# Expert weights of a two-layer hybrid block: gate and up loaded, awaited and released by halves of K

## The chip, the cores and the metric

The kernel runs on one core of a Trainium2 chip. The metric is device time in microseconds (us) for one execution of the whole program; the median of several runs is compared.

## What is computed

The reference is a two-layer transformer block for one sequence of 256 tokens of width 1024, in fp32. Layer 0 mixes tokens by sliding-window and compressed sparse attention, layer 1 by latent attention; each mixer is followed by a residual and a layer norm, then a mixture of experts, then a residual and a layer norm. The change lies in the mixture:

```python
s = sigmoid(xf @ router_w)                       # 256 tokens, 64 experts
...                                              # 4 of 8 groups, then top 6 experts per token
for each expert e, tokens tok routed to it, weights w:
    h = silu(xf[tok] @ w_gate[e]) * (xf[tok] @ w_up[e])     # (n, 1024) @ (1024, 256), twice
    routed[tok] += (h @ w_down[e]) * w                       # (n, 256) @ (256, 1024)
shared = (silu(xf @ sh_gate) * (xf @ sh_up)) @ sh_down
return routed + shared
```

Each expert has three matrices of 1 MiB. Both layers have 64 experts of their own, and the kernel goes through all of them.

## The kernel before

**Experts in pairs.** Each expert gets a capacity of 64 token slots in a pass (CAP, line 55). Two experts form a pair, and their slots fill 128 rows of PSUM. Eight experts form a group: its tokens are gathered into `xg` in one go (`pe_gather`, line 623), and its four pairs j = 0 to 3 follow. There are 8 groups, so 32 pairs per layer; p is a pair's number, i its group.

**Steps of a pair on TensorE** (`pe_experts`, `group`). `pe_gate_up` (line 660) makes gate and up in PSUM bank 2 over the 8 chunks c of K = 1024, for the two experts e in turn. ScalarE applies silu (line 1008), VectorE multiplies (line 1393), TensorE turns the result (`pe_turn`, line 692) and `pe_down` (line 680) makes the output of 1024 columns. ScalarE and VectorE copy that out as a high and a low part (lines 1001 and 1402), and `pe_combine` (line 706) adds them to the tokens' sums one pair later, in two turns around `pe_turn`. During pair 3 of a group the gather for the next group runs as well. The shared expert's products for the second block of tokens stand ahead of pair 12 (line 559, group 3), its down products ahead of pair 20 (line 586, group 5).

**Where the weights lie.** `ring` has four slots of 24 KB per partition. Slots 0 and 1 hold the even pair, 2 and 3 the odd one. In a slot lie gate, up and down, 8 KB each per partition: partition p has the rows 8p to 8p+7 of gate and of up (K is split as k = 8 p + c), each matrix in one run of 8 KB, in HBM and in the slot alike, and the rows 2p and 2p+1 of down.

**Who loads them.** SyncE issues all loads, in program order, on one queue. The first four experts are loaded ahead of the phase (`load_expert`). `refills` (lines 347 to 356) is a hardware loop over rounds of two pairs: it waits until the pair's product of line 660 is done (`gu_pe`, one count per expert), issues gate and up of the two experts four ahead (four transfers of 1 MiB, line 324), waits until the pair's product of line 680 is done (`down_pe`), and issues their down matrices (two transfers, line 327). A slot's gate and up part thus comes free as a whole.

**Who waits for them.** `pe_gate_up` begins with a wait per expert for all of gate and up (`gu{k}_in`, 32 per turn of a slot), then for the gathered tokens and for bank 2. `pe_down` waits per expert for the down matrix (`dn{k}_in`). ScalarE's silu waits for both counts of `gu_pe`. Pair 0 of a layer is `first`: it waits at each chunk c for the gathered chunk.

**Behind the phase of layer 0** SyncE loads the norm's weights, and, when pair 30 is done, layer 1's input matrix into the ring (line 405), which line 865 uses.

Of the kernel before, what the change touches and what calls it, by code (L numbers as in the profile page):

```python
# [72 lines left out]
def constants():  # L73
# [25 lines left out]
    for tc in range(TC):  # L99
# [7 lines left out]
BOTH = dict(  # L107
    ln_mix_in=32, ln_ffn_in=32, wout_in=16, shared_in=32, shdown_in=16, router_in=32, moec_in=16, qk_pe=6, qk_act=6, score_pe=12,
    max_dve=24, exp_act=12, ptr_pe=12, ptr_act=12, pv_pe=12, o_dve=4, norm_dve=12, out_pe=2, lnmix_dve=2, lnffn_dve=2,
    logit_pe=1, sig_act=1, gate_dve=1, sgu_pe=2, ssilu_act=2, sh_dve=2, sht_pe=2, sht_act=2, sdown_pe=2,  # L110
    rank_pe=1, rank_dve=1, blank_pool=1, table_dve=1, groups_dve=1, acc_pe=2, xt_pe=8, xt_act=6, xt_dve=2)
EACH = ["pick_dve", "slots_pe", "gates_dve", "gather_pe", "xhi_act", "xlo_dve", "xg_act", "xg_dve",
        "gu_pe", "silu_act", "h_dve", "spread_dve", "ht_pe", "ht_act", "down_pe", "ya_act", "yd_dve", "half_pe", "comb_pe"] + [f"{part}{k}_in" for part in ("gu", "dn") for k in range(NSLOT)]
SEMS = (
    ["const_in", "x_in", "cmpw_in", "small1_in"]
    + [f"win_in{c}" for c in range(4)]
# [11 lines left out]
def bass_hybrid_block(nc, x, w_in0, sinks, pe_k, ck1, ck2, pe_v, cv1, cv2, w_out0, w_in1, q_norm,  # L128
# [3 lines left out]
    with ctx:  # L132
# [196 lines left out]
        def one(w, L, e):  # L329
            return w[L, bass.ds(e, 1)].rearrange("a k n -> (a k) n")  # L330

        def expert_gate_up(sp, L, k, e):
            load_gate_up(sp, slot[k], one(e_gate, L, e), one(e_up, L, e), sem[f"gu{k}_in{L}"])

        def expert_down(sp, L, k, e):
            load_down(sp, slot[k], one(e_down, L, e), sem[f"dn{k}_in{L}"])

        def load_expert(sp, L, k, e):
            expert_gate_up(sp, L, k, e)
# [7 lines left out]
        def refills(sp, L):  # L347
            n_rounds = pass_groups(sp) * GP // NPAIR
            with sp.Fori(0, n_rounds - 1) as i:
                for j in range(NPAIR):  # L350
                    sp.wait_ge(sem[f"gu_pe{L}"], (i * NPAIR + j + 1) * 2)
                    for k in (2 * j, 2 * j + 1):
                        expert_gate_up(sp, L, k, ((i + 1) * NSLOT + k) % NE)
                    sp.wait_ge(sem[f"down_pe{L}"], (i * NPAIR + j + 1) * 2)
                    for k in (2 * j, 2 * j + 1):
                        expert_down(sp, L, k, ((i + 1) * NSLOT + k) % NE)
# [284 lines left out]
        def pe_gate_up(pe, L, i, j):  # L641

            p, turn = i * GP + j, i * (GP // NPAIR) + j // NPAIR
            for e in range(2):
                pe.wait_ge(sem[f"gu{j % NPAIR * 2 + e}_in{L}"], (turn + 1) * 32)
            first = isinstance(p, int) and p == 0
            if j == 0 and not first:
                pe.wait_ge(sem[f"xg_act{L}"], (i + 1) * 4)
                pe.wait_ge(sem[f"xg_dve{L}"], (i + 1) * 4)
            if first:  # L650
                pe.wait_ge(sem["sh_dve"], TC * L + 1)
            else:
                pe.wait_ge(sem[f"h_dve{L}"], p)
            if shared_step(i, j, SHARED_UP):
                pe.wait_ge(sem["sh_dve"], TC * L + 2)
            for c in range(KC):
                if first:
                    pe.wait_ge(sem[f"{'xg_dve' if c % 2 else 'xg_act'}{L}"], c // 2 + 1)
                for e in range(2):
                    mm = pe.matmul(BANK[2][CAP * e:CAP * e + CAP, :], xg[:, c, 2 * j + e, :],  # L660
                                   expert(slot[j % NPAIR * 2 + e])[0][:, c], start=c == 0, stop=c == KC - 1)
                    if c == KC - 1:
                        mm.then_inc(sem[f"gu_pe{L}"], 1)

        def pe_down(pe, L, i, j, last):

            p, turn = i * GP + j, i * (GP // NPAIR) + j // NPAIR
            pe.wait_ge(sem[f"ht_act{L}"], p + 1)
            for e in range(2):
                pe.wait_ge(sem[f"dn{j % NPAIR * 2 + e}_in{L}"], (turn + 1) * 16)  # L670
            if j == GP - 1 and not last:
                pe.wait_ge(sem[f"xg_act{L}"], (i + 2) * 4)
                pe.wait_ge(sem[f"xg_dve{L}"], (i + 2) * 4)
            elif not isinstance(p, int) or p:
                pe.wait_ge(sem[f"ya_act{L}"], p)
                pe.wait_ge(sem[f"yd_dve{L}"], p)
            for half in range(2):
                for c in range(2):
                    for e in range(2):
                        mm = pe.matmul(PS[0][CAP * e:CAP * e + CAP, half * 512:(half + 1) * 512], ht[:, c, CAP * e:CAP * e + CAP],  # L680
                                       expert(slot[j % NPAIR * 2 + e])[1][:, c, half * 512:(half + 1) * 512], start=c == 0, stop=c == 1)
                        if half and c:
                            mm.then_inc(sem[f"down_pe{L}"], 1)
# [293 lines left out]
        def act_moe(act, L):  # L977
# [24 lines left out]

            def silu(p):

                act.wait_ge(sem[f"gu_pe{L}"], (p + 1) * 2)
                if not isinstance(p, int) or p:
                    act.wait_ge(sem[f"h_dve{L}"], p)
                nc.scalar.activation(sg, BANK[2][:, 0:DE], ACT.Silu).then_inc(sem[f"silu_act{L}"], 1)  # L1008
# [600 lines left out]
```

## Time and profile before

| | |
|---|---|
| median of 3 runs | 1361.3 us (1356.18, 1361.3, 1366.25) |
| the profiled execution | 1367.81 us |
| its span, first to last instruction | 1366.0 us |
| mean granted TensorE clock | 0.952 of full |
| TensorE matmul busy | 1248.0 us (91%) |
| VectorE, ScalarE busy | 366.1, 254.9 us |
| read from HBM | 442.59 MB, 325 GB/s over the span |

Line numbers (L660) are those of the kernel before. PE is TensorE's matmuls, PEld its weight loads, DVE is VectorE, ACT ScalarE, POOL GpSimd, SPq the queue of SyncE. Busy time of pipelined matmuls is modelled, so a busy PE isn't PE at its peak. A row in order of time gives start, length, engine, line, operation, output and inputs, and in brackets the engine's idle time before it with what ended it; "issue" means that nothing which the profile shows ended it. PEclk is the granted clock, 1.00 for 2.4 GHz. The two expert phases run from about 214 to 690 us and from 870 to 1345 us.

### The profile page before, as it was taken

To read this page: it belongs to the slowest core of one execution; us is meant where nothing else is said; L and a number is where in the kernel's file an instruction comes from. 1 tells how busy PE (TensorE), PEld (TensorE's weight loads), DVE (VectorE), ACT (ScalarE), POOL (GpSimd) and SP (SyncE) were. 2 spreads that over 40 slices of the span, in tenths; PEclk is the share of its full clock that TensorE was granted. 3 is DMA by queue.
4 is the path that set the end of the run, shared out by engine and by line. 5 is a ranking of instruction groups with operands and counts; after the bars stand their busy time and mean duration, and the time that the engine had idled before them with its cause. 6 is when DMAs were issued, how large, how long until landed. Compare 5 with 4: busy or idle time off the path is not lost.

```text
span 1366.0 us, 15840 instructions
## 1 busy us (share of the span) xinstructions
PE 1248.0 (91%) x6183; PEld 570.7 (42%) x6183; DVE 366.1 (27%) x751; ACT 254.9 (19%) x532; POOL 16.0 (1%) x22
## 2 busy tenths in 40 slices
PE   7988988999999999999968898899999999999994
PEld 3556553434343443434334564443434343343431
DVE  0376362212121221212132255421211121121213
ACT  0025321211111111211112632111111121111110
POOL 0000010000000000000000001000000000000000
PEclk9976889999999999999989988999999999999997
DMA  9542044999989999999972604399999899999992
GB/s 334 190 191 87 1 193 196 421 421 421 422 346 424 421 421 399 421 420 422 423 284 93 275 1 165 145 421 422 420 422 412 356 421 421 396 421 421 421 421 106
DMA packets 67579, 444.52 MB, mean 325 GB/s; under 512 B 7616, under 2 KB 11968, under 8 KB 16192
## 3 DMA queue, kind: packets, MB, share of 16 engines
q1 hardware_dynamic: 67520, 443.66, 79.2%
q8 instruction: 45, 0.74, 0.2%
q14 instruction: 14, 0.11, 0.0%
HBM read 442.59 MB, written 1.05 MB: 325 GB/s over the span
## 4 chain that ended last, share of the span: by engine, by line
PE 84%; DVE 7%; ACT 5%; issue 3%; DMA 1%; POOL 0%; POOLq 0%; DVEq 0%; SPq 0%
PE psum L660 33%; PE psum L680 17%; PE psum L623 5%; PE psum L772 4%; PE psum L531 4%; PE psum L706 4%; PE psum L559 2%; PE psum L692 2%; DVE room L1393 2%; PE psum L865 2%; PE psum L476 1%; ACT room L1008 1%; PE psum L891 1%; ACT arena L994 1%; PE psum L636 1%
## 5 line engine op out<-in xcount | busy, mean ns | idle before, releaser
L660 PE MATMUL psum<-ring,arena 128*64 128x512 f32 x2048 | 458.5, 600 | 12.4 <-issue 12.4
L660 PEld LDWEIGHTS psum<-ring,arena 128*64 128x64 f32 x2048 | 159.1, 138 | 300.5 <-issue 300.2
L680 PE MATMUL psum<-ring,room 128*64 128x512 f32 x1024 | 233.8, 598 | 4.1 <-ACT room L1015 1.8
L1402 DVE TENSOR_TENSOR y_low<-psum,y_high 128x1024 fp32r<-128x1024 f32 x64 | 78.4, 1224 | 354.2 <-ACT y_high L1001 354.2
L1393 DVE SCALAR_TENSOR_TENSOR room<-room,arena,psum 128x256 f32<-128x256 f32 x64 | 30.7, 480 | 370.9 <-ACT room L1008 370.9
L680 PEld LDWEIGHTS psum<-ring,room 128*64 128x64 f32 x1024 | 72.3, 136 | 133.7 <-issue 116.9
L1001 ACT CAST y_high<-psum 128x1024 fp32r<-128x1024 f32 x64 | 64.8, 1012 | 252.6 <-PE psum L680 252.6
L1008 ACT ACTIVATE room<-psum 128x256 f32<-128x256 f32 x64 | 24.6, 384 | 417.2 <-PE psum L660 417.2
L623 PE MATMUL psum<-onehot,x_high 128*128 128x256 f32 x256 | 76.6, 326 | 9.7 <-ACT arena L994 3.2
L706 PE MATMUL psum<-y_high,spread 32*128 32x512 f32 x512 | 65.0, 497 | 5.0 <-issue 4.9
L623 PE MATMUL psum<-onehot,x_low 128*128 128x256 f32 x256 | 66.3, 284 | 0.0
L623 PEld LDWEIGHTS psum<-onehot,x_high 128*128 128x128 f32 x256 | 48.2, 188 | 26.0 <-ACT arena L994 13.6
L772 PE MATMUL psum<-ring,room 128*128 128x512 f32 x128 | 58.0, 614 | 0.8 <-issue 0.8
L1384 DVE COPY arena<-psum 128x512 f32<-128x512 f32 x64 | 44.2, 691 | 43.6 <-PE psum L623 43.6
L706 PE MATMUL psum<-y_low,spread 32*128 32x512 f32 x512 | 51.8, 392 | 0.0
L994 ACT COPY arena<-psum 128x512 f32<-128x512 f32 x64 | 37.5, 586 | 62.4 <-PE psum L623 62.4
L706 PEld LDWEIGHTS psum<-y_high,spread 32*128 32x128 f32 x512 | 24.5, 181 | 58.7 <-issue 55.5
L692 PE MATMUL psum<-cst,room 128*128 128x128 f32 x128 | 27.3, 295 | 23.5 <-DVE room L1393 23.5
L623 PEld LDWEIGHTS psum<-onehot,x_low 128*128 128x128 f32 x256 | 48.5, 189 | 0.0
L772 PEld LDWEIGHTS psum<-ring,room 128*128 128x128 f32 x128 | 25.1, 198 | 31.8 <-issue 30.6
L1015 ACT COPY room<-psum 128x256 f32<-128x256 f32 x64 | 23.8, 372 | 73.1 <-PE psum L692 73.1
L692 PEld LDWEIGHTS psum<-cst,room 128*128 128x128 f32 x128 | 12.8, 140 | 51.6 <-issue 31.5
(219 smaller groups left out, 910.3 us busy)
## 6 DMA issues: line engine op xcount, KB each, us to landing
ring<-in_expert_w_gate SPq DMA_DIRECT2D x128, 1024.0 KB, 13.1
ring<-in_expert_w_up SPq DMA_DIRECT2D x128, 1024.0 KB, 15.2
ring<-in_expert_w_down SPq DMA_DIRECT2D x128, 1024.0 KB, 15.1
ring<-in_swa_nsa_w_in SPq DMA_DIRECT2D x8, 1036.0 KB, 16.0
room<-in_swa_nsa_w_out SPq DMA_DIRECT2D x1, 4096.0 KB, 18.1
room<-in_mla_w_out SPq DMA_DIRECT2D x1, 4096.0 KB, 15.5
ring<-in_mla_w_in SPq DMA_DIRECT2D x1, 2688.0 KB, 15.8
ring<-in_mla_w_uq SPq DMA_DIRECT2D x1, 2304.0 KB, 8.4
```

The source lines that it names most:

```text
L531: mm = pe.matmul(OUT[tc][:, half * 512:(half + 1) * 512], attot[L][:, c, tc * P:(tc + 1) * P], wout[:, c, half * 512:(half + 1) * 512], st ...
L623: mm = pe.matmul(got[:, :, tc, :], part[:, tc, c, :], onehot[:, tc, :, tc, :], start=part is xhi, stop=part is xlo)
L660: mm = pe.matmul(BANK[2][CAP * e:CAP * e + CAP, :], xg[:, c, 2 * j + e, :], expert(slot[j % NPAIR * 2 + e])[0][:, c], start=c == 0, stop=c ...
L680: mm = pe.matmul(PS[0][CAP * e:CAP * e + CAP, half * 512:(half + 1) * 512], ht[:, c, CAP * e:CAP * e + CAP], expert(slot[j % NPAIR * 2 + e ...
L692: mm = pe.transpose(BANK[3][:, c * P:(c + 1) * P], hh[:, c, :], ident)
L706: mm = pe.matmul(ACC[tc][:, half * 512:(half + 1) * 512], spread[rows, j, tc * P:(tc + 1) * P], part[rows, half * 512:(half + 1) * 512], s ...
L772: return pe.matmul(BANK[2 * n + tc], xcol[:, c, tc * P:(tc + 1) * P], win0[:, c, n * 512:(n + 1) * 512], start=c == 0, stop=c == KC - 1)
L994: nc.scalar.copy(xg[:, c, :, :], v(BANK[0], e=GE, s=CAP)).then_inc(sem[f"xg_act{L}"], 1)
L1001: nc.scalar.copy(yhi, PS[0][:, :]).then_inc(sem[f"ya_act{L}"], 1)
L1384: V.tensor_copy(xg[:, c, :, :], v(BANK[1], e=GE, s=CAP)).then_inc(sem[f"xg_dve{L}"], 1)
L1393: V.scalar_tensor_tensor(hh, byc(sg), gslot[:, j, 0:1], byc(BANK[2][:, DE:2 * DE]), ALU.mult, ALU.mult).then_inc(sem[f"h_dve{L}"], 1)
L1402: V.tensor_tensor(ylo, PS[0][:, :], yhi.bitcast(F32), ALU.subtract).then_inc(sem[f"yd_dve{L}"], 1)
```

## The change

Gate and up of an expert are each loaded in two transfers, by halves of K: chunks c = 0 to 3 (half a) and c = 4 to 7 (half b). A half is a run of 4 KB per partition, and one transfer is 512 KB. The halves have semaphores of their own, shared by the two experts of a pair (`gua`, `gub`, 64 per turn); the down matrices of a pair now share one as well. The product waits for half a at c = 0 and for half b at c = 4. It counts `gu_pe` at c = 3 and at c = 7, four counts per pair, and `refills` issues half a of both experts after the first two and half b after all four. The waits for the gathered tokens, for bank 2 and for the shared expert now stand ahead of the wait for weights. An unused semaphore, `sdown_pe`, goes.

```diff
 BOTH = dict(
     ln_mix_in=32, ln_ffn_in=32, wout_in=16, shared_in=32, shdown_in=16, router_in=32, moec_in=16, qk_pe=6, qk_act=6, score_pe=12,
     max_dve=24, exp_act=12, ptr_pe=12, ptr_act=12, pv_pe=12, o_dve=4, norm_dve=12, out_pe=2, lnmix_dve=2, lnffn_dve=2,
-    logit_pe=1, sig_act=1, gate_dve=1, sgu_pe=2, ssilu_act=2, sh_dve=2, sht_pe=2, sht_act=2, sdown_pe=2,
+    logit_pe=1, sig_act=1, gate_dve=1, sgu_pe=2, ssilu_act=2, sh_dve=2, sht_pe=2, sht_act=2,
     rank_pe=1, rank_dve=1, blank_pool=1, table_dve=1, groups_dve=1, acc_pe=2, xt_pe=8, xt_act=6, xt_dve=2)
 EACH = ["pick_dve", "slots_pe", "gates_dve", "gather_pe", "xhi_act", "xlo_dve", "xg_act", "xg_dve",
-        "gu_pe", "silu_act", "h_dve", "spread_dve", "ht_pe", "ht_act", "down_pe", "ya_act", "yd_dve", "half_pe", "comb_pe"] + [f"{part}{k}_in" for part in ("gu", "dn") for k in range(NSLOT)]
+        "gu_pe", "silu_act", "h_dve", "spread_dve", "ht_pe", "ht_act", "down_pe", "ya_act", "yd_dve", "half_pe", "comb_pe"] + [f"{part}{k}_in" for part in ("gua", "gub", "dn") for k in range(NPAIR)]
 SEMS = (
     ["const_in", "x_in", "cmpw_in", "small1_in"]
     + [f"win_in{c}" for c in range(4)]
@@ -329,11 +329,19 @@
         def one(w, L, e):
             return w[L, bass.ds(e, 1)].rearrange("a k n -> (a k) n")
 
+        def expert_half(sp, L, k, e, half):
+            for i, w in enumerate((e_gate, e_up)):
+                at, n = i * KC * DE, KC // 2 * DE
+                sp.dma_start(slot[k][:, at + half * n:at + (half + 1) * n],
+                             one(w, L, e).rearrange("(p c) f -> p (c f)", c=KC)[:, half * n:(half + 1) * n])\
+                  .then_inc(sem[f"gu{'ab'[half]}{k // 2}_in{L}"], 16)
+
         def expert_gate_up(sp, L, k, e):
-            load_gate_up(sp, slot[k], one(e_gate, L, e), one(e_up, L, e), sem[f"gu{k}_in{L}"])
+            for half in range(2):
+                expert_half(sp, L, k, e, half)
 
         def expert_down(sp, L, k, e):
-            load_down(sp, slot[k], one(e_down, L, e), sem[f"dn{k}_in{L}"])
+            load_down(sp, slot[k], one(e_down, L, e), sem[f"dn{k // 2}_in{L}"])
 
         def load_expert(sp, L, k, e):
             expert_gate_up(sp, L, k, e)
@@ -348,9 +356,10 @@
             n_rounds = pass_groups(sp) * GP // NPAIR
             with sp.Fori(0, n_rounds - 1) as i:
                 for j in range(NPAIR):
-                    sp.wait_ge(sem[f"gu_pe{L}"], (i * NPAIR + j + 1) * 2)
-                    for k in (2 * j, 2 * j + 1):
-                        expert_gate_up(sp, L, k, ((i + 1) * NSLOT + k) % NE)
+                    for half in range(2):
+                        sp.wait_ge(sem[f"gu_pe{L}"], (i * NPAIR + j) * 4 + 2 * half + 2)
+                        for k in (2 * j, 2 * j + 1):
+                            expert_half(sp, L, k, ((i + 1) * NSLOT + k) % NE, half)
                     sp.wait_ge(sem[f"down_pe{L}"], (i * NPAIR + j + 1) * 2)
                     for k in (2 * j, 2 * j + 1):
                         expert_down(sp, L, k, ((i + 1) * NSLOT + k) % NE)
@@ -641,8 +650,6 @@
         def pe_gate_up(pe, L, i, j):
 
             p, turn = i * GP + j, i * (GP // NPAIR) + j // NPAIR
-            for e in range(2):
-                pe.wait_ge(sem[f"gu{j % NPAIR * 2 + e}_in{L}"], (turn + 1) * 32)
             first = isinstance(p, int) and p == 0
             if j == 0 and not first:
                 pe.wait_ge(sem[f"xg_act{L}"], (i + 1) * 4)
@@ -654,20 +661,21 @@
             if shared_step(i, j, SHARED_UP):
                 pe.wait_ge(sem["sh_dve"], TC * L + 2)
             for c in range(KC):
+                if c % 4 == 0:
+                    pe.wait_ge(sem[f"gu{'ab'[c // 4]}{j % NPAIR}_in{L}"], (turn + 1) * 64)
                 if first:
                     pe.wait_ge(sem[f"{'xg_dve' if c % 2 else 'xg_act'}{L}"], c // 2 + 1)
                 for e in range(2):
                     mm = pe.matmul(BANK[2][CAP * e:CAP * e + CAP, :], xg[:, c, 2 * j + e, :],
                                    expert(slot[j % NPAIR * 2 + e])[0][:, c], start=c == 0, stop=c == KC - 1)
-                    if c == KC - 1:
+                    if c % 4 == 3:
                         mm.then_inc(sem[f"gu_pe{L}"], 1)
 
         def pe_down(pe, L, i, j, last):
 
             p, turn = i * GP + j, i * (GP // NPAIR) + j // NPAIR
             pe.wait_ge(sem[f"ht_act{L}"], p + 1)
-            for e in range(2):
-                pe.wait_ge(sem[f"dn{j % NPAIR * 2 + e}_in{L}"], (turn + 1) * 16)
+            pe.wait_ge(sem[f"dn{j % NPAIR}_in{L}"], (turn + 1) * 32)
             if j == GP - 1 and not last:
                 pe.wait_ge(sem[f"xg_act{L}"], (i + 2) * 4)
                 pe.wait_ge(sem[f"xg_dve{L}"], (i + 2) * 4)
@@ -1002,7 +1010,7 @@
 
             def silu(p):
 
-                act.wait_ge(sem[f"gu_pe{L}"], (p + 1) * 2)
+                act.wait_ge(sem[f"gu_pe{L}"], (p + 1) * 4)
                 if not isinstance(p, int) or p:
                     act.wait_ge(sem[f"h_dve{L}"], p)
                 nc.scalar.activation(sg, BANK[2][:, 0:DE], ACT.Silu).then_inc(sem[f"silu_act{L}"], 1)
```

## Rows read from the trace of the kernel before

**Rows 1.** The page: busy engines, then the DMA line in 40 slices.

```profile
PE 1248.0 (91%) x6183; PEld 570.7 (42%) x6183; DVE 366.1 (27%) x751; ACT 254.9 (19%) x532; POOL 16.0 (1%) x22
...
DMA  9542044999989999999972604399999899999992
```

**Rows 2.** The page, DMA issues: one of the three expert matrices (the others alike).

```profile
ring<-in_expert_w_gate SPq DMA_DIRECT2D x128, 1024.0 KB, 13.1
```

**Rows 3.** Windows of two clock stretches and of the DMA stream; the header names the columns.

```profile
core 0: us, PE busy (x) PEld busy (x) DVE busy (x) ACT busy (x) POOL busy (x), PEclk, DMA share, GB/s
...
676.00:680.00 4.00, 3.29 (x12) 1.32 (x14) 1.04 (x1) 0.00 (x0) 0.00 (x0) 0.74 1.00 415
...
224.00:300.00 76.00, 73.78 (x402) 28.77 (x400) 14.98 (x26) 12.20 (x20) 0.00 (x0) 1.00 1.01 422
...
400.00:410.00 10.00, 8.37 (x40) 2.71 (x42) 1.41 (x4) 1.40 (x4) 0.00 (x0) 1.00 0.44 163
...
525.00:535.00 10.00, 9.50 (x56) 3.23 (x54) 1.41 (x4) 1.32 (x3) 0.00 (x0) 1.00 0.86 340
...
1057.00:1067.00 10.00, 8.37 (x42) 2.72 (x40) 1.41 (x4) 0.76 (x2) 0.00 (x0) 1.00 0.46 159
...
1178.00:1190.00 12.00, 11.50 (x64) 3.87 (x62) 1.42 (x4) 0.94 (x3) 0.00 (x0) 1.00 0.87 347
```

**Rows 4.** TensorE in order of time, layer 0: two group starts with no stop between.

```profile
399.89 7.09 PE L660 MATMUL psum<-ring,arena 128*64 128x512 f32 x32
...
409.03 3.65 PE L680 MATMUL psum<-ring,room 128*64 128x512 f32 x16 [0.46 <-ACT room L1015]
...
456.72 7.04 PE L660 MATMUL psum<-ring,arena 128*64 128x512 f32 x32
```

**Rows 5.** Stops ahead of line 660: first layer 0, then layer 1.

```profile
  issue: 6.0, 7
...
  issue: 6.4, 7
```

**Rows 6.** TensorE in order of time: gate and up products that began after a stop.

```profile
369.90 8.78 PE L660 MATMUL psum<-ring,arena 128*64 128x512 f32 x32 [1.98 <-issue]
...
676.71 8.78 PE L660 MATMUL psum<-ring,arena 128*64 128x512 f32 x32 [1.99 <-issue]
...
1150.80 7.09 PE L660 MATMUL psum<-ring,arena 128*64 128x512 f32 x32 [0.92 <-issue]
...
1332.28 8.78 PE L660 MATMUL psum<-ring,arena 128*64 128x512 f32 x32 [1.99 <-issue]
```

**Rows 7.** SyncE's queue: first refill of layer 0 (four gate and up issues), then of layer 1.

```profile
221.78 0.35 SPq L324 DMA_DIRECT2D ring<-in_expert_w_gate  x1
...
223.28 0.59 SPq L324 DMA_DIRECT2D ring<-in_expert_w_up  x1
...
876.95 0.34 SPq L324 DMA_DIRECT2D ring<-in_expert_w_gate  x1
```

**Rows 8.** Windows in which transfers in rows of 4 KB ran alone or nearly so.

```profile
4.00:6.00 2.00, 0.00 (x0) 0.00 (x0) 0.00 (x0) 0.00 (x0) 0.00 (x0) 1.00 1.02 391
...
42.00:52.00 10.00, 10.00 (x25) 4.37 (x24) 0.69 (x1) 1.17 (x2) 0.00 (x0) 1.00 1.03 410
...
712.00:722.00 10.00, 9.17 (x39) 5.77 (x38) 2.01 (x5) 2.04 (x6) 0.70 (x1) 1.00 1.00 407
```

**Rows 9.** The page, DMA issues: the matrix that moves from 42 to 52 us.

```profile
room<-in_swa_nsa_w_out SPq DMA_DIRECT2D x1, 4096.0 KB, 18.1
```

**Rows 10.** TensorE in order of time: pair 0, with a wait at every chunk, and pair 1.

```profile
214.39 7.09 PE L660 MATMUL psum<-ring,arena 128*64 128x512 f32 x32
...
227.02 7.04 PE L660 MATMUL psum<-ring,arena 128*64 128x512 f32 x32
```

**Rows 11.** SyncE and TensorE: load of the next layer's input matrix, and its first product.

```profile
674.76 0.33 SPq L405 DMA_DIRECT2D ring<-in_mla_w_in  x1
...
704.04 2.93 PE L865 MATMUL psum<-ring,room 128*128 128x512 f32 x3 [0.68 <-ACT room L932]
```

## The prediction

> **What bounds the kernel now.** I read the page's totals first. TensorE is busy 91% of the span, but the DMA line stands at 9 in nearly every slice of the two expert phases (8th to 20th and 27th to 39th) [rows 1]. So both have to be asked, and which of them waits for the other. The expert weights come as matrices of 1 MiB, three per expert [rows 2], six for the pair of experts of one step. Where the stream runs full it moves 422 GB/s (224 to 300 us) [rows 3]; I use 421. A pair's 6 MiB = 6.29 MB then take 14.94 us: 9.96 for gate and up (4.19 MB), 4.98 for down. TensorE's demand is read from two group starts with no stop between, at 399.89 and 456.72: 56.83 us for four pairs, 14.2 us a pair [rows 4]. The DMA stream is 5% slower than the products, and the products of a pair can't begin before its weights are there. So the phase is bound by the loads wherever the slack runs out, and by TensorE just after the steps that carry extra products (shared expert), where the slack comes back.
>
> Next, TensorE in order of time, for rows of line 660 with idle time before them. There are 14 such stops, 7 in each layer, 6.0 and 6.4 us together [rows 5]; "issue" as releaser means that no engine of the profile released them, and I take them to be load waits, since the landing of gate and up is the one wait left there. The last of each layer is 1.99 us, and the four of nearly 2 us are each followed by a product of 8.78 us where the others take 7.09 or 7.04 [rows 4, 6]: 1.69 us more. That is the clock: after the stop at 676.71 the granted clock of 676 to 680 us is 0.74, part of it at 1.2 GHz and part at 2.4 [rows 3]. The stop of 0.92 us is followed by 7.09, so it cost no clock [rows 6]. All that late loads cost TensorE is 12.4 + 4 x 1.69 = 19.2 us (of the four, two are shown for layer 0, one for layer 1; the fourth is like them). That is the ceiling of what this change can give back there.
>
> The windows also show where the stream runs dry: 163 and 340 GB/s in 400 to 410 and 525 to 535 us, which against 421 is 6.1 + 1.9 = 8.0 us lost; in layer 1, 6.2 + 2.1 = 8.3 us [rows 3]. Both places are behind the shared expert's products: TensorE is late there, no slot is free, and nothing can be issued.
>
> **The change, part by part.** *Release by halves.* The first half of gate and up is free after half of the product, 3.5 us earlier. SyncE's first refill is issued at 221.78 in layer 0 and 876.95 in layer 1 [rows 7], with the stream idle before. Both move 3.5 us forward, to 218.3 and 873.4. At the dry places the stream also gets work 3.5 us earlier, and more: it is further behind TensorE by then. In layer 0 the refills issued before pair 12 fill it until about 218.3 + 1 + 12 x 15.3 (below) = 403 us, while pair 12, which starts at 399.89 less the 3.7 us of stop and slow clock at 369.90 (smaller stops left aside), frees its first half at 399.7. I take the dry time as gone.
>
> *Wait by halves.* A product may start when half a has landed and needs half b only 3.5 us later. Where half b is last, 3.5 us of product stand behind it instead of 7.0, and after a long stop 8.8.
>
> *Rows of 4 KB instead of 8.* This is the price. The trace of before has rows of 4 KB in other loads: 410 GB/s in 42 to 52 us, 407 in 712 to 722, and 391 in 4 to 6 [rows 8]. The first is one matrix of 4 MiB [rows 9], the second its like in layer 1, the third is mostly x in a short window. The bounds for gate and up are therefore 391 and 421. I take 408, from the two long windows: 10.28 us for gate and up, 15.26 a pair. The Trainium skill ("DMA: Bandwidth & Descriptors", "Why small descriptors are slow") says that each packet costs about 3 cycles beside its 32-byte beats. By that, halving 8 KB would cost (128 + 3) / (128 + 1.5), an estimate of 1.2%, and 416 GB/s; the rows say 3%, and I go by the rows.
>
> *More issues.* SyncE issues eight transfers for gate and up per pair instead of four, at (223.28 - 221.78) / 3 = 0.5 us each [rows 7]. Four take 2.0 us and feed the stream for 5.1, so it stays ahead. Behind them on its queue stand only the down refills, issued 5 us later. Costed at nothing; if that cover were gone it is 2 us once per dry restart.
>
> *Waits inside the product.* One more wait per pair in TensorE's instruction stream, with two fewer at the heads. Pair 0 already waits at every chunk and takes 7.09 against 7.04 [rows 10], so between 0 and 0.05 us a pair; 64 pairs give 0 to 3 us, part of it beside load waits. I take 0.
>
> *Down weights and the next layer's.* Down shares one semaphore per pair: nothing. It lands 5 us behind half b, while TensorE gets to it 3.5 + 2.05 us behind it (399.89 + 7.09 to 409.03) [rows 4]: just hidden, as it was. The next layer's input matrix is issued at 674.76 and first used at 704.04 [rows 11]; all of this moves forward together.
>
> **The sum.** Before, in layer 0, the last pair's gate and up stand 29 x 14.94 + 9.96 = 443.2 us of stream behind the first issue; 221.78 + 443.2 + 8.0 dry = 673.0; the product began at 676.71, so 3.7 us are latency of start and landing. After: 29 x 15.26 + 10.28 = 452.8; 218.3 + 452.8 + 3.7 = 674.8 for half b, and 3.5 more is 678.3. Before, that product ended at 676.71 + 8.78 = 685.5: 7.2 us earlier. TensorE itself could be done at 685.5 - 6.0 - 3.4 = 676.1, so the stream still decides, by 2 us. Layer 1 in the same way: before, 876.95 + 443.2 + 8.3 = 1328.5 against 1332.28, latency 3.8; after, 873.4 + 452.8 + 3.8 + 3.5 = 1333.5 against 1341.1, 7.6 us. Together 14.8. In the last pair TensorE now waits 1.6 us in the middle, between the 0.92 that left the clock alone and the 1.99 that didn't. I count one of two clock falls, 1.7 us. That leaves 13 us. The profiled execution took 1367.8 us, with 1.8 around its span of 1366.0, and lies 6.5 above the median of 1361.3. So 1354.8 on its own scale, and on the median's **1348.3 us**.
>
> **The rivals.** (1) *TensorE is the floor.* If rows of 4 KB run at 421 like those of 8, half b lands at 218.3 + 443.2 + 3.7 = 665.2, all stops go, and the gain is the ceiling, 19.2 us: 1342. For it: parts of the second 4 KB window go faster than its mean. Against: 410 over ten steady microseconds.
> (2) *The lead is eaten.* At 404 GB/s (10.38 us; 15.36 a pair) half b lands at 218.3 + 455.8 + 3.7 = 677.8; with 3.5 and a clock fall of 1.7 that is 683.0 against 685.5, and 2.8 us better in layer 1: 5.3 together, 1356. For it: every transfer is now only 0.5 MiB, with its own completion, where the 410 was seen in one of 4 MiB.
> (3) *The stream is the price: slower.* The rate at which nothing is gained is where 29 pairs and one half take 685.5 - 3.5 - 3.7 - 218.3 = 460.0 us, which is 10.52 us for gate and up, 399 GB/s. At 391 [rows 8] it is 466.3 us, the product ends at 691.8, 6.3 us later than before, and 6 in layer 1: 1373.6. For it: the shortest window, and that the halves leave 4 KB gaps in what is read. The skill's same page ("Rules for kernel authors") asks for 1 MiB or more per transfer for full bandwidth, which speaks against this change; the 1 MiB transfers here run at 422 because many are queued, so no run yet shows what 0.5 MiB would do.
>
> **How the numbers follow.** Forecast (9 to 17 us gained) 0.42, rival 1 0.15, rival 2 0.25, rival 3 0.18. About what a measurement can tell from no change is 1%, 13.6 us: faster by more holds rival 1 and somewhat over half of the forecast, 0.38; within 1% the rest of it, rival 2 and the near end of rival 3, 0.47; slower 0.15. The range, 1340 to 1367, reaches from rival 1 into rival 3.
>
> **What would show it.** In the profile of after: gate and up as 256 transfers each of 512 KB; full windows of the expert phases near 414 GB/s (the mix of 408 and 421), which is the number that decides; no dry windows near 400 and 525 us; the first refill at 218.3; line 660's stops under 4 us in all and no product near 8.8 us; the last one of layer 0 ending near 678 on this scale. The prediction is wrong if those full windows show 408 or less, if the stream still runs dry, or if the stops stay at 12 us.

## The result and the profile after

The changed kernel takes 1357.4 us (median of 20 runs) against 1361.9 for the kernel before: a ratio of 0.9961, interval 0.9948 to 0.9974, so some 5 us faster. The forecast was 13 us faster, 1348.3: the direction was right and the size was over twice the measured one. The profiled execution of after took 1356.2 us with a span of 1354.4; that of before had taken 1367.8. Between these two single executions lie 11.6 us, between the medians only 4.5. Both differences have to be explained.

The page of the changed kernel, its totals, the DMA line in 40 slices, line 669 (line 660 before) and the new transfers:

```profile
PE 1238.0 (91%) x6183; PEld 565.0 (42%) x6183; DVE 366.4 (27%) x751; ACT 255.1 (19%) x532; POOL 16.0 (1%) x22
...
DMA  9533045999999999999982703499999999999993
...
L669 PE MATMUL psum<-ring,arena 128*64 128x512 f32 x2048 | 453.0, 593 | 11.2 <-DMA ring<-in_expert_w_up 11.2
...
ring<-in_expert_w_gate SPq DMA_DIRECT2D x256, 512.0 KB, 15.0
```

The two expert phases now stand at 9 without the 8 of before [rows 1], and gate and up are 256 transfers of 512 KB each. The stops ahead of the products are hardly fewer: 11.2 us in 11 places, after 12.4 in 14 [rows 5]. Windows of the DMA stream in the same profile (the last column is GB/s):

```profile
core 0: us, PE busy (x) PEld busy (x) DVE busy (x) ACT busy (x) POOL busy (x), PEclk, DMA share, GB/s
...
218.00:222.00 4.00, 2.35 (x14) 0.69 (x12) 1.42 (x4) 0.76 (x2) 0.00 (x0) 1.00 0.92 265
...
222.00:223.00 1.00, 1.00 (x8) 0.33 (x6) 0.00 (x0) 0.00 (x0) 0.00 (x0) 1.00 0.99 385
...
223.00:225.00 2.00, 2.00 (x12) 0.68 (x10) 0.00 (x0) 0.00 (x0) 0.00 (x0) 1.00 1.03 420
...
226.00:228.00 2.00, 2.00 (x12) 0.67 (x10) 1.23 (x1) 0.15 (x1) 0.00 (x0) 1.00 1.01 338
...
230.00:300.00 70.00, 67.89 (x375) 26.81 (x373) 13.76 (x25) 11.20 (x19) 0.00 (x0) 1.00 1.02 413
...
395.00:405.00 10.00, 8.37 (x42) 2.71 (x40) 1.42 (x4) 0.76 (x2) 0.00 (x0) 1.00 1.03 418
...
520.00:530.00 10.00, 9.50 (x56) 3.29 (x54) 2.64 (x5) 1.77 (x3) 0.00 (x0) 1.00 1.01 412
```

A full window shows 413 GB/s where it was 422 [rows 3]; that gives 6.29 MB / 0.413 = 15.23 us a pair. Less the 4.98 us of down, gate and up take 10.25, which is 409 GB/s for rows of 4 KB. The places where the stream ran dry, near 400 and 525 us, are full: 418 and 412. But the start is new. The first refill leaves SyncE at 216.22, 3.95 us behind pair 0's start (7.39 before), as forecast; then the stream moves only 265 GB/s for four microseconds, at a busy share of 0.92. Before, it was at full rate from 224 us on, two microseconds after its first issue [rows 3, 7]. Layer 1 starts in the same way, first issue at 866.83:

```profile
868.00:872.00 4.00, 2.37 (x12) 0.63 (x8) 1.42 (x4) 0.76 (x2) 0.00 (x0) 1.00 0.91 244
```

TensorE in order of time at the end of layer 0, the gate and up products of the last pairs:

```profile
642.06 7.07 PE L669 MATMUL psum<-ring,arena 128*64 128x512 f32 x32
...
654.65 3.60 PE L669 MATMUL psum<-ring,arena 128*64 128x512 f32 x16
...
659.48 3.65 PE L669 MATMUL psum<-ring,arena 128*64 128x512 f32 x16 [1.23 <-DMA ring<-in_expert_w_up]
...
669.67 3.65 PE L669 MATMUL psum<-ring,arena 128*64 128x512 f32 x16 [0.76 <-DMA ring<-in_expert_w_up]
...
674.69 3.65 PE L669 MATMUL psum<-ring,arena 128*64 128x512 f32 x16 [1.36 <-DMA ring<-in_expert_w_up]
```

No product is preceded by a stop of 2 us any more, as in [rows 6]; instead the halves wait, and half b is the late one: 1.23, then 0.76 for half a and 1.36 for half b of the last pair. No half takes longer than 3.65. From the start of pair 0's product (212.27) to the end of the last one the phase takes 674.69 + 3.65 - 212.27 = 466.1 us, where [rows 6, 10] give 676.71 + 8.78 - 214.39 = 471.1. In layer 1 it is 466.3 after 471.5. I call this length the phase; it is what the change can move.

### The profile page after: what moved, and what is told of

It is laid out like the page before. It is cut to its first block, busy times and chain, and to the rows that moved or that the text cites. A ratio compares the mean times of both kernels' runs of the same rounds, so it can differ in the third digit from the quotient of the medians.

```text
span 1354.4 us, 16574 instructions
## 1 busy us (share of the span) xinstructions
PE 1238.0 (91%) x6183; PEld 565.0 (42%) x6183; DVE 366.4 (27%) x751; ACT 255.1 (19%) x532; POOL 16.0 (1%) x22
## 4 chain that ended last, share of the span: by engine, by line
PE 68%; SPq 11%; DVE 7%; DMA 6%; ACT 5%; issue 3%; POOL 1%; POOLq 0%; DVEq 0%
PE psum L669 25%; PE psum L688 13%; SPq L335 9%; DMA ring<-in_expert_w_up 5%; PE psum L780 4%; PE psum L540 4%; PE psum L632 4%; PE psum L714 3%; SPq L327 2%; PE psum L568 2%; PE psum L873 2%; PE psum L700 1%; PE psum L485 1%; DVE room L1401 1%; PE psum L899 1%
## 5 line engine op out<-in xcount | busy, mean ns | idle before, releaser
L669 PE MATMUL psum<-ring,arena 128*64 128x512 f32 x2048 | 453.0, 593 | 11.2 <-DMA ring<-in_expert_w_up 11.2
L669 PEld LDWEIGHTS psum<-ring,arena 128*64 128x64 f32 x2048 | 153.5, 137 | 297.4 <-issue 279.0
```

## The experiments

Each is compared with the kernel before on the same chip.

**The parts of the change, one by one.** Three kernels have the halves and drop one or both of their uses.

```diff
 # split_only and release_only: wait for both halves at the head
-                if c % 4 == 0:
-                    pe.wait_ge(sem[f"gu{'ab'[c // 4]}{j % NPAIR}_in{L}"], (turn + 1) * 64)
+                if c == 0:
+                    for h in "ab":
+                        pe.wait_ge(sem[f"gu{h}{j % NPAIR}_in{L}"], (turn + 1) * 64)
 # split_only and wait_only: issue all again only after the whole product
-                        sp.wait_ge(sem[f"gu_pe{L}"], (i * NPAIR + j) * 4 + 2 * half + 2)
+                        sp.wait_ge(sem[f"gu_pe{L}"], (i * NPAIR + j) * 4 + 4)
```

split_only:

> Gate and up in halves with rows of 4 KB as in the changed kernel, but the product waits for both halves at its head and all four are issued again only after the whole product. My theory (the changed kernel's full windows run at 413 GB/s against 421 before, and this price takes back most of the lead): 6.29 MB a pair take 15.23 us instead of 14.94, 0.29 us x 60 refilled pairs = 17 us later, so 1.0 to 1.3% slower than before (14 to 18 us). Rival A (the price is nothing and both leads are simply smaller than I forecast): within 3 us of before. Rival B (the clock): stops of TensorE near 2 us ahead of products are more frequent than before and each may cost a clock fall of 1.7 us, so over 18 us slower.

release_only:

> As the changed kernel, but the product waits for both halves at its head; the halves are still released and issued again one by one. My theory: the stream has its 3.5 us lead and no dry windows, but half b has the whole product behind it and stops are at the head again, up to 2 us: 1 us faster to 4 us slower than before. Rival A (no price for 4 KB rows): 7 us faster or more, as each of the two leads gives half of the forecast. Rival C (only the wait by halves helps): as split_only, over 10 us slower than before.

wait_only:

> As the changed kernel, but all four transfers of a pair's gate and up are issued only after its whole product; the product still waits half by half. My theory: 1 us faster to 4 us slower than before, full windows at 413 GB/s, dry windows near 400 and 525 us as before. Rival A (no price for 4 KB rows): 7 us faster or more. Rival C (only the wait by halves helps): as fast as the changed kernel, 4 to 5 us faster than before.

| kernel | median, us | before, us | ratio (95%) |
|---|---|---|---|
| split_only | 1389.8 | 1365.1 | 1.0202 (1.0174 to 1.0231) |
| release_only | 1372.0 | 1365.1 | 1.0061 (1.0038 to 1.0084) |
| wait_only | 1369.3 | 1365.1 | 1.0042 (1.0023 to 1.0061) |
| the changed kernel | 1357.4 | 1361.9 | 0.9961 (0.9948 to 0.9974) |

Cutting the transfers alone costs 2.0% by the ratio, 28 us (25 between the medians), more than the 17 of the rate: the price is large. By the ratios, release by halves takes 19 us of it away, the wait by halves 22, both together 33. Each alone ended worse than I expected (8 and 6 us slower, where I had said 4 at most), so the rate was not all of the price. Rival A (no price) fell in all three, rival C (only the wait by halves helps) in both kernels that could show it. Rival B of split_only came out as it said, over 18 us: six products of that profile take 8.8 us, each behind a stop of 2.1 to 2.9 us, and that is some 10 us of clock. The profile of split_only shows the rest: the stops of TensorE, then its full windows and the restart after a dry stretch.

```profile
PE psum L670 <- DMA ring<-in_expert_w_up: 34.9, 20, 2.9
...
408.00:411.00 3.00, 1.54 (x8) 0.35 (x4) 1.32 (x4) 0.63 (x2) 0.00 (x0) 1.00 0.15 35
...
411.00:415.00 4.00, 3.83 (x18) 1.35 (x20) 0.09 (x1) 0.22 (x2) 0.00 (x0) 1.00 0.89 257
...
230.00:300.00 70.00, 66.63 (x367) 26.73 (x365) 13.76 (x25) 11.20 (x19) 0.00 (x0) 1.00 1.02 413
```

The full windows are at 413 as in the changed kernel, and from 411 to 415 us the stream crawls at 257 again. So it is slow behind every restart, three times in layer 0 (near 221, 411 and 538 us), while the changed kernel restarts once a layer. With one lead alone the stream still falters near 404 us, in release_only and then in wait_only:

```profile
404.00:406.00 2.00, 0.49 (x4) 0.20 (x2) 1.37 (x4) 0.68 (x2) 0.00 (x0) 1.00 0.91 242
```

```profile
406.00:408.00 2.00, 2.00 (x12) 0.61 (x10) 0.00 (x0) 0.00 (x0) 0.00 (x0) 1.00 0.91 248
```

In wait_only I had expected the dry windows of the kernel before; it has 392 GB/s from 395 to 405 us, so it doesn't run dry there, but it drops to the slow rate. Only the two leads together keep the stream full. I take that as the reason why each is worth more than its own 3.5 us a layer.

**Row or number of transfers?** *short_rows* keeps 128 + 128 transfers of 1 MiB, all waits and all releases of the kernel before, and only halves the rows. *whole_blocks* is the changed kernel with the same split of K, so that a half is one unbroken block in HBM. *partition_halves* was meant to give eight transfers a pair with rows of 8 KB.

```diff
 # short_rows (in whole_blocks: one transfer per half, of w[512 h:512 h + 512] as "(p c) f -> p (c f)")
+                sp.dma_start(slot[k][:, i * KC * DE:(i + 1) * KC * DE].rearrange("p (h n) -> p h n", h=2),
+                             one(w, L, e).rearrange("(h p c) f -> p h (c f)", h=2, c=KC // 2)).then_inc(...)
 # both: the gathered tokens' columns in the same order, here and in x_low
-   nc.scalar.copy(xhi[:, tc, :, :], xrow[:, tc, :].rearrange("p (q c) -> p c q", c=KC))
+   nc.scalar.copy(xhi[:, tc, :, :].rearrange("p (h c) q -> p h c q", h=2),
+                  xrow[:, tc, :].rearrange("p (h q c) -> p h c q", h=2, c=KC // 2))
 # partition_halves, from before
+            for part in range(2):
+                q = slice(part * P // 2, (part + 1) * P // 2)
+                ... sp.dma_start(slot[k][q, ...], one(w, L, e).rearrange("(p c) f -> p (c f)", c=KC)[q])
```

short_rows:

> From the kernel before, with the transfers of 1 MiB, their number and all waits and releases kept, but K split as k = 512 h + 4 p + c, so that each transfer has 256 rows of 4 KB instead of 128 of 8 KB. Theory R (the price of 0.29 us a pair is the row's): full windows at 413 GB/s and 15 to 28 us slower than before, as split_only. Theory N (it is the number of transfers, 8 a pair for gate and up): full windows at 421 and as before within 3 us.

whole_blocks:

> As the changed kernel, but K is split so that a half is one unbroken block of 512 KB in HBM (k = 512 h + 4 p + c instead of 8 p + c, with the gathered tokens laid out to match); rows are still 4 KB. Theory G (the loss of the halves in flight comes from reading 4 KB of every 8 KB: 260 to 270 GB/s for 5 us after each restart of the stream, where rows of 8 KB are at full rate after 1.5 us): restarts near full rate, 2 us a layer back, 3 to 6 us faster than the changed kernel. Theory R (the row's size alone is the price): as the changed kernel within 2 us, with 413 GB/s in full windows and the same slow start.

partition_halves:

> From the kernel before: gate and up of an expert in four transfers of 512 KB as in the changed kernel, but cut by partitions (64 rows of 8 KB each), all awaited and issued together as before. Theory R (the price lies in the rows of 4 KB): as the kernel before within 3 us, full windows at 421 GB/s. Theory N (the price lies in the number of transfers, 8 a pair for gate and up): as the kernel split_only, 20 to 28 us slower than before, full windows at 413.

Windows, in this order: short_rows behind its first issue at 223.53, then with a full stream; whole_blocks behind its first issue at 218.0; partition_halves over several pairs, then while gate and up move, then while down moves.

```profile
226.00:228.00 2.00, 2.00 (x12) 0.65 (x10) 0.00 (x0) 0.00 (x0) 0.00 (x0) 1.00 1.03 422
...
230.00:300.00 70.00, 67.79 (x374) 26.80 (x372) 14.07 (x26) 11.22 (x20) 0.00 (x0) 1.00 1.02 414
```

```profile
220.00:224.00 4.00, 2.35 (x12) 0.69 (x10) 1.42 (x4) 0.76 (x2) 0.00 (x0) 1.00 0.97 368
```

```profile
260.00:400.00 140.00, 89.30 (x418) 36.14 (x420) 17.53 (x34) 13.53 (x23) 0.00 (x0) 0.80 1.01 248
...
276.00:290.00 14.00, 13.66 (x86) 7.77 (x84) 3.98 (x10) 3.10 (x6) 0.00 (x0) 1.00 1.03 216
...
294.00:298.00 4.00, 2.76 (x8) 0.96 (x10) 0.00 (x0) 0.00 (x0) 0.00 (x0) 0.68 1.01 412
```

short_rows runs at 414 GB/s with transfers of 1 MiB, and takes 1378.1 us against 1363.4 (1.0100, 1.0080 to 1.0121), 14 to 15 us more. So the lower rate is the row's, not the number's, as theory R had it; the time is at the near end of what I expected. It is half of split_only's price, and its stream restarts at full rate (422 GB/s from 226 us). The slow restarts of split_only cost an estimated 4 x (1 - 257 / 413) = 1.5 us each, 9 us for six in two layers, which is most of the difference of 14. In this stream a transfer takes about 15 us from issue to landing, so several are always under way; 1 MiB and 512 KB in rows of 4 KB then run alike, at 414 and 413. The Trainium skill ("DMA: Bandwidth & Descriptors", "Rules for kernel authors") asks for 1 MiB or more per transfer for the highest bandwidth. The full windows here show no gain from it, and no run has the transfers one at a time. By the packet rule of the same page of the Trainium skill ("Why small descriptors are slow") 4 KB would cost an estimated 1.2% against 8 KB. Measured is 409 against 421, which is 2.9%, and the measurement decides.

whole_blocks has 368 GB/s in the four microseconds in which the changed kernel has 265. Theory G holds for the slow restart: it goes with rows of 4 KB that leave 4 KB out between them, not with rows of 4 KB as such, as short_rows shows too. whole_blocks took 1356.5 us against 1364.1 (0.9944, 0.9925 to 0.9963). That is 2 to 3 us better than the changed kernel by the ratios, less than the 3 to 6 that I expected, and the intervals overlap, so the gain in time is not shown. The phases of its one profile are 464.6 and 465.8 us, 1.5 and 0.5 shorter than those of the changed kernel; in layer 1 its last half b came late, behind a stop of 2.84 us.

partition_halves says nothing on its question, since it fell apart in another way: 248 GB/s over whole pairs, and 2106 to 2228 us in its six executions. While the transfers to 64 of the 128 partitions run, the stream moves 216 GB/s, half the rate, though both halves are queued together; while down runs, in transfers to all 128, it is at 412. The same section of the Trainium skill ("DMA: Bandwidth & Descriptors", "Rules for kernel authors") asks for 128 partitions for the highest bandwidth. Here the trace agrees, 216 against 421.

**The same leads without the price.** *by_expert* and *by_matrix* keep rows of 8 KB and cut the product elsewhere: at the expert, and between gate and up.

```diff
 # by_expert: SyncE waits for and refills each expert by itself
-            for c in range(KC): ... for e in range(2): ...
+            for e in range(2):
+                pe.wait_ge(sem[f"gu{j % NPAIR * 2 + e}_in{L}"], (turn + 1) * 32)
+                for c in range(KC): ...
 # by_matrix: semaphore gu{2 j + m} for matrix m of both experts; SyncE refills gate, then up
+            for m in range(2):
+              pe.wait_ge(sem[f"gu{j % NPAIR * 2 + m}_in{L}"], (turn + 1) * 32)
+              for c in range(KC):
+                for e in range(2):
+                    mm = pe.matmul(BANK[2][CAP * e:CAP * e + CAP, m * DE:(m + 1) * DE], xg[:, c, 2 * j + e, :],
+                                   expert(slot[j % NPAIR * 2 + e])[0][:, c, m], start=c == 0, stop=c == KC - 1)
```

by_expert:

> From the kernel before, with transfers of 1 MiB and rows of 8 KB kept: the product runs over all chunks of expert 0 and then of expert 1, waits for each expert's gate and up at the head of its chunks, and each expert's gate and up are issued again after its own half of the product. The same two leads of 3.5 us without the price. My theory: full windows at 421 GB/s, nearly all load stops gone: 12 to 19 us faster than before (0.9 to 1.4%), so 8 to 14 us faster than the changed kernel. Rival A (the price is nothing): as the changed kernel, 4 to 5 us faster than before. Rival B (most of the 19 us of the profiled execution were clock falls that the median execution doesn't have): 8 to 12 us faster. If chunks of one expert in a row run slower than the two in turn (0.22 us from start to start now), slower by 64 x 32 x the difference.

by_matrix, one execution:

> From the kernel before, with rows of 8 KB and transfers of 1 MiB: the product does gate of both experts over all chunks, then up, in matmuls of 256 columns; it waits for and releases the two gate matrices and the two up matrices by themselves. If the columns set the pace (7.0 us a pair as before): 8 to 15 us faster than before. If the weight loads do, twice as many at 0.137 us, 64 x 0.137 = 8.8 us a pair: TensorE takes 16 us a pair and the time is some 110 us longer.

by_matrix, six executions:

> The kernel by_matrix again, timed in rounds (gate of both experts, then up; rows of 8 KB, both leads of 3.5 us). If its single time stands: 15 to 20 us faster than before (ratio 0.986 to 0.989), 421 GB/s in full windows, no stop for gate and up. If that one execution was a lucky one: under 12 us faster.

TensorE in order of time: a gate and up product of by_expert, then the first and last of layer 0 in by_matrix, then a full window of by_matrix.

```profile
246.04 12.24 PE L659 MATMUL psum<-ring,arena 128*64 128x512 f32 x32
```

```profile
215.75 7.13 PE L664 MATMUL psum<-ring,arena 128*64 128x256 f32 x64
...
669.67 7.10 PE L664 MATMUL psum<-ring,arena 128*64 128x256 f32 x64
```

```profile
230.00:300.00 70.00, 67.87 (x536) 38.78 (x534) 14.03 (x26) 11.20 (x19) 0.00 (x0) 1.00 1.01 421
```

by_expert takes 12.24 us for the product that takes 7.04 when the experts alternate [rows 4], and 1675.7 us in all, 23% more. The two experts write the two halves of the 128 rows of PSUM. When they alternate, two matmuls and their two weight loads start together every 0.43 us, one for each half; here one does, but for the few around the change of expert. The weight loads in order of time, in the kernel before and then in by_expert:

```profile
240.16 0.14 PEld L660 LDWEIGHTS psum<-ring,arena 128*64 128x64 f32 x2 [0.29 <-issue]
...
240.59 0.14 PEld L660 LDWEIGHTS psum<-ring,arena 128*64 128x64 f32 x2 [0.28 <-issue]
```

```profile
246.47 0.14 PEld L659 LDWEIGHTS psum<-ring,arena 128*64 128x64 f32 x1 [0.29 <-issue]
...
246.90 0.14 PEld L659 LDWEIGHTS psum<-ring,arena 128*64 128x64 f32 x1 [0.29 <-issue]
```

My condition in the expectation, that chunks in a row may run slower, covers it all: 64 x 5.2 = 333 us, where 311 were measured, and nothing can be read of the loads. by_matrix keeps the alternation. It has twice the matmuls, of 256 columns, and twice the weight loads, yet takes 7.08 to 7.13: the columns set the pace, not the weight loads. With 421 GB/s, both leads and no stop on line 664, it took 1344.8 us in one execution and 1345.1 in the median of six others, against 1361.6 (0.9865, 0.9834 to 0.9896): 16 us faster than before between the medians, 18 by the ratio, and more than the 8 to 15 that I expected first. Its phases are 669.67 + 7.10 - 215.75 = 461.0 and 461.1 us. That beats both kernels.

**The floor.** *no_down_loads* leaves out every refill of the down matrices and their waits behind the first turn of each slot: all later pairs use the first four experts' down matrices.

```diff
-                    sp.wait_ge(sem[f"down_pe{L}"], (i * NPAIR + j + 1) * 2)
-                    for k in (2 * j, 2 * j + 1):
-                        expert_down(sp, L, k, ((i + 1) * NSLOT + k) % NE)
```

> From the kernel before, with no refill of the down matrices (the first four experts' stay in use; outputs differ), so that the stream needs 9.96 us a pair, far under TensorE's 14.2. It measures TensorE's floor. Theory K (a late load costs the stop alone in most executions, 12.4 us together): 12 to 14 us faster than the median of before, phases of 461.7 us (from pair 0's start to the end of the last gate and up product). Rival (the ceiling of my prediction holds for the median too, 19.2 us): 19 us faster.

It took 1345.2 us against 1363.4 (0.9862, 0.9839 to 0.9884): 18 us, with phases of 458.7 us. This measures the ceiling for any work on the loads. It is close to the 19.2 us that I had summed from stops and clock, and over theory K's 12 to 14.

**How much of it is the clock?** The remaining kernels are the kernel before (before_again, before_third, before_fourth) and the changed one (after_again, after_third), unchanged, one profile each.

before_again:

> The kernel before, unchanged, for a second profile. Theory K (the profiled execution of before, 1367.8 us with a clock of 0.952 where the median is 1362 to 1365, had more clock falls in the expert phases than most): the four stops of 2 us ahead of products are there again, but fewer than four of the products behind them take 8.8 us, and the time is shorter by 1.7 us for each one missing. Rival (falls follow every stop of 2 us): four products of 8.8 us in this profile too, and other executions differ elsewhere.

before_third:

> The kernel before, unchanged, a third profile. Theory K: stops as in the other two (12.4 us), products of 8.8 us behind none to some of the stops of 2 us, and a time that follows their number at 1.7 us each: 1360 with none, 1367 with four.

before_fourth:

> The kernel before, a fourth profile. Theory K: 0 to 4 falls, phases of 467.8 us plus 1.7 per fall. Rival (the four falls of the first profile are the rule, the second was the exception): 3 or 4.

after_again:

> The changed kernel, unchanged, for a second profile. Theory K: its stops are shorter (up to 1.4 us), so again no half product slowed in the expert phases, 466 us a phase as in the first profile. Rival: clock falls show up in some executions of this kernel too, 1.7 us each.

after_third:

> The changed kernel, a third profile. Theory K (clock falls behind stops are a matter of the execution: 0 and 1 so far in this kernel, 4, 0 and 3 in the kernel before): 0 to 2 falls, phases of 466 us plus 1.7 per fall. Rival (the split stops avoid falls altogether and the one seen was an exception): none.

The last gate and up product in TensorE's order of time, of layer 1 in before_again, of layer 0 in before_fourth, of layer 1 (half b) in after_third; then a window over the start of the first and one over the start of the second:

```profile
1326.47 7.09 PE L660 MATMUL psum<-ring,arena 128*64 128x512 f32 x32 [1.95 <-issue]
```

```profile
680.06 8.78 PE L660 MATMUL psum<-ring,arena 128*64 128x512 f32 x32 [1.97 <-issue]
```

```profile
1327.49 5.35 PE L669 MATMUL psum<-ring,arena 128*64 128x512 f32 x16 [2.35 <-DMA ring<-in_expert_w_up]
```

```profile
1326.00:1330.00 4.00, 3.53 (x18) 1.51 (x20) 0.83 (x1) 0.00 (x0) 0.00 (x0) 1.00 1.00 415
```

```profile
680.00:684.00 4.00, 3.94 (x12) 1.61 (x14) 0.41 (x1) 0.00 (x0) 0.00 (x0) 0.62 1.00 415
```

The stop is the same, 1.95 and 1.97 us; once the granted clock stays at 1.00 and the product takes 7.09, once it is 0.62 over four microseconds, part of it at 1.2 GHz, and the product takes 8.78. In after_again and after_third the last half b of layer 1 took 5.35 instead of 3.65, against what I expected of after_again. There the stop ahead of it had grown as well, to 2.29 and 2.35 us from the 1.33 of the first profile, so such a phase is 2.6 us longer, not 1.7. "Falls" counts such products in both layers:

| profile | time, us | both phases, us | falls |
|---|---|---|---|
| before, first | 1367.8 | 942.6 | 4 |
| before_again | 1360.0 | 935.7 | 0 |
| before_third | 1360.7 | 940.3 | 3 |
| before_fourth | 1370.6 | 942.7 | 4 |
| after, first | 1356.2 | 932.4 | 0 |
| after_again | 1358.3 | 935.0 | 1 |
| after_third | 1359.7 | 934.7 | 1 |

The means are 940.3 us with 2.75 falls before and 934.0 with 0.67 after: 6.3 us apart, of which the falls are 2.08 x 1.7 = 3.5. That fits the 5 us of the medians, as far as four and three profiles can say, with phases from 935.7 to 942.7 us before. Falls of the kernel before are a matter of the execution, as theory K said; that most executions have few, as I also expected, isn't borne out, since two of four have all. What decides between a fall and none behind the same stop stays open. Nor does the whole time follow the falls as before_third's expectation had it: with three it took as long as before_again with none. The rest of the program, outside the two phases, takes from 420.3 to 427.9 us in these profiles; its mean is 424.4 us before and 424.1 after, so the change shows in the phases alone.

## Why the prediction missed

*Rows of 4 KB at 408 GB/s.* Right: 409 from the full windows, which show 413 where I had said near 414. That it is a matter of rows was also right (short_rows).

*Dry windows gone, first refill 3.5 us earlier.* Right: 418 and 412 GB/s where 163 and 340 had been, and the first issue 3.44 us earlier behind pair 0.

*The stream at full rate from its first byte.* Wrong, and the first step that failed. I took the latency of 3.7 us over from rows of 8 KB and put a slow restart at nothing. Halves that leave gaps start at 265 GB/s for over four microseconds: from 218 to 222 that is 4 x (1 - 265 / 413) = 1.4 us lost, and the window of 226 to 228, at 338, loses 0.4 more. The sum without a clock fall put the end of both phases at 678.3 - 214.39 = 463.9 and 1333.5 - 869.56 = 463.9 us; measured were 466.1 and 466.3, together 4.6 us late. The slow start is 1.8 of the 2.2 us in layer 0. Since the rate was also a little better than forecast (29 x 15.23 + 10.25 = 451.9 us instead of 452.8), some 1.3 us a layer have no cause that I can show.

*The fall counted for the changed kernel.* I had taken 1.7 us off for one. The first profile has none, so on the profiled executions the forecast of 13 stands against 942.6 - 932.4 = 10.2. The other two profiles have one each, so one was a fair price for the typical execution.

*The baseline's clock.* The second step that failed: "All that late loads cost TensorE is 12.4 + 4 x 1.69 = 19.2 us". That was true of that execution. The gain was summed against its two phases, 942.6 us, and then taken off the median. The mean of four profiles is 940.3: by that, 2.3 us of the gain weren't there to be had in the typical execution.

Against the means the miss adds up so. The sum had the changed kernel's phases at 463.9 + 463.9 + 1.7 = 929.5 us, and the mean is 934.0: 4.5 us from the slow start and what stays open beside it. It had the baseline at 942.6 instead of 940.3: 2.3 us. Together they lead from 13.1 to 6.3, and the ratio's 5.3 us, with its interval of 3.5 to 7.1, holds that. With so few profiles the split between the two is rough.

*Stops under 4 us.* Wrong: 11.2, so one of the three signs of being wrong came true, stops that stay at 12. The 4 was less than the sum itself held: 678.3 - 676.1 = 2.2 us in each layer. The slow start and what goes with it adds 4.6. The rest is TensorE's own work: 466.1 us less 5.6 of stops are 460.5, where the kernel before, less its stops and two falls, had 461.7. That lengthens the waits and not the time. Part of it are eight short waits ahead of the down products, 1.4 us in both layers together, which are gone.

*Waits inside the product, at nothing.* Right: products without a stop take 7.04 to 7.09 us in both kernels.

*Issues costed at nothing.* The stream's rate doesn't show a cost, though SyncE's time per issue was not the 0.5 us that I had read (below).

*The rivals.* Rival 2 has the right time, 1356, but not by its way, as the rate wasn't 404. Rival 3 named the gaps, and they do cost, but behind a restart and not in full windows, which stood at 413 and not at 399 or less. Rival 1's ceiling was right as a ceiling: no_down_loads gained 18 us, and by_matrix 16.

What stays open is why gapped halves are slow behind a restart; whole_blocks shows that the gaps matter, not how. Open as well are the 1.3 us a layer above and the late last half b of layer 1, which in three of four profiles with halves and both leads came 1 to 1.5 us later than in the first.

## What to carry to other kernels

Where two engines' demands differ by 5%, a finer hand-over pays most if the pieces keep their form. Here the cut between gate and up, which leaves the rows and the interleaving of matmuls as they are, gained 16 us, and the one that halves the rows 5. Price a finer transfer behind a restart of the stream as well as in full windows. And before a term read from one execution is taken off a median, ask whether it is there in every execution: a clock fall behind a stop was there 4, 0, 3 and 4 times out of 4.

## What was not expected of the hardware

*SyncE can be held up by its own issues.* SyncE's queue in the changed kernel, the second expert's half b of a refill, then the down matrices:

```profile
318.78 0.33 SPq L335 DMA_DIRECT2D ring<-in_expert_w_gate  x1
...
319.20 5.08 SPq L335 DMA_DIRECT2D ring<-in_expert_w_up  x1
...
326.13 0.81 SPq L327 DMA_DIRECT2D ring<-in_expert_w_down  x2
```

An issue that takes 0.38 us elsewhere takes 5.08; over all of them the median for the up matrix is 0.93 us and the longest 5.65. The stream was full meanwhile (411 to 417 GB/s), so no time was lost that the traces show. In the kernel before, the longest issue of an expert's matrix was 1.18 us. Long issues also appear in short_rows (up to 3.99 us) and in partition_halves (up to 3.53 for up), which has rows of 8 KB, so short rows are not their only condition; what sets them is not shown.

*Half the partitions, half the rate*: 216 GB/s against 421. *Matmuls into the two halves of PSUM's 128 rows run beside each other only when the halves alternate*: two start together every 0.43 us, against one every 0.43. *Weight loads of twice the number stay hidden*: 64 per product at 0.137 us each, 8.8 us in sum, within a product of 7.1.
